# Attention probabilities turned by a product with a diagonal tile of reciprocal sums, in a three-block float32 program

### What does this kernel compute?

```python
# first block: a chunk of 64 queries sees itself and the 8 chunks before it
scores = jnp.einsum('bcqhd,bckhd->bhcqk', qc, kb) * (Dh ** -0.5) + bias[None, :, None, :, :]
scores = jnp.where(valid[None, None, :, None, :], scores, -1e30)
probs = jax.nn.softmax(scores, axis=-1)
out = jnp.einsum('bhcqk,bckhd->bcqhd', probs, vb)
# second block: a window of 128 keys to either side, with a sink value in the softmax
# third block: a neighbourhood of 8 x 16 positions on a grid
s = s + bias
p = jax.nn.softmax(s.reshape(B, N_HEADS, GRID_W, kh * KW), axis=-1)
out = jnp.einsum("bhwij,bhiwjd->bhwd", p, v_win)
```

### Which lines change?

VectorE no longer scales the probabilities. It multiplies the identity tile (128 x 128) by the column of reciprocals, once for each head and step, and TensorE multiplies each probability tile, as the stationary operand, by this diagonal tile in an ordinary product, so that the transposed tile comes out scaled. The number of products is that of the transposes. In local attention one reciprocal serves both heads. In band and near attention a memset of one column, with its wait, stands once ahead of the eight steps instead of in each. The band attention's loop over pairs of head pairs is written out, on each engine. Buffers for the diagonal tiles are added.

```diff
--- before.py
+++ after.py
@@ -35,8 +35,8 @@
 class Buffers:
 
 
-    def __init__(self, q_t, k_t, v_tok, v_t, scores, probs, probs_t, total, bias):
-        self.q_t, self.k_t, self.v_tok, self.v_t, self.scores = q_t, k_t, v_tok, v_t, scores
+    def __init__(self, q_t, k_t, v_tok, v_t, scores, probs, inverse, probs_t, total, bias):
+        self.q_t, self.k_t, self.v_tok, self.v_t, self.scores, self.inverse = q_t, k_t, v_tok, v_t, scores, inverse
         self.probs, self.probs_t, self.total, self.bias = probs, probs_t, total, bias
 
 
@@ -181,16 +181,16 @@
         next_sum = at("next_sum", 24, [P, TOK])
         out_rows = at("out_rows", 24, [P, KT, TOK])
 
-        def attention_buffers(base, kib, probs_kib, bias_kib, bias_width):
+        def attention_buffers(base, kib, probs_kib, inverse_kib, bias_kib, bias_width):
             return Buffers(
                 q_t=at(base + "q_t", kib, [P, TOK]), k_t=at(base + "k_t", kib + 4, [P, TOK]),
                 v_tok=at(base + "v_tok", kib + 8, [P, TT, P]), v_t=at(base + "v_t", kib + 12, [P, TOK]),
                 scores=at(base + "scores", kib + 12, [P, 2, 640]),
                 probs_t=at(base + "probs_t", kib + 17, [P, 2, 2, 5, P]),
                 total=at(base + "att_sum", kib + 27, [P, TOK]), probs=at(base + "probs", probs_kib, [P, 2, 2, 640]),
-                bias=at(base + "bias", bias_kib, [P, 2, bias_width]))
-
-        band = attention_buffers("band_", 88, 152, 190, ATT_BIAS_1)
+                inverse=at(base + "inverse", inverse_kib, [P, 2, 2, P]), bias=at(base + "bias", bias_kib, [P, 2, bias_width]))
+
+        band = attention_buffers("band_", 88, 152, 162, 190, ATT_BIAS_1)
         att_hi = at("att_hi", 120, [P, 4, TOK], F32R)
         att_lo = at("att_lo", 136, [P, 4, TOK], F32R)
 
@@ -246,7 +246,7 @@
         mix_hi = at("mix_hi", 176.6875, [P, TOK], F32R)
         mix_lo = at("mix_lo", 120, [P, TOK], F32R)
 
-        local = attention_buffers("local_", 120, 151, 182.25, 3 * P)
+        local = attention_buffers("local_", 120, 151, 196.125, 182.25, 3 * P)
         local.q_t = at("local_queries", 124, [P, TOK])
         local.k_t = conv_in[:, 1, 4:TOK + 4]
         window_scores = at("window_scores", 190, [P, 2, 2, 392])
@@ -262,7 +262,7 @@
         near = Buffers(
             q_t=at("near_q_t", 140.625, [P, TOK]), k_t=at("near_k_t", 144.625, [P, TOK]),
             v_tok=at("near_v_tok", 148.625, [P, TT, P]), v_t=at("near_v_t", 156.625, [P, TOK]), scores=None,
-            probs=at("near_probs", 152.625, [P, 2, 2, 640]), probs_t=at("near_probs_t", 162.625, [P, 2, 2, 5, P]),
+            inverse=at("near_inverse", 197.625, [P, 2, 2, P]), probs=at("near_probs", 152.625, [P, 2, 2, 640]), probs_t=at("near_probs_t", 162.625, [P, 2, 2, 5, P]),
             total=at("near_att_sum", 172.625, [P, TOK]), bias=None)
         near_bias = at("near_bias", 188.625, [P, 2, 2, 576])
         near_hi = at("near_hi", 176.625, [P, TOK], F32R)
@@ -724,8 +724,9 @@
 
                 def turn(bank, side, c, at):
                     w = min(P, count - c * P)
-                    return pe.transpose(turned[bank][0:w, at * P:(at + 1) * P],
-                                        a.probs[:, p % 2, side, ahead + c * P:ahead + c * P + w], ident[:, :])
+                    return pe.matmul(turned[bank][0:w, at * P:(at + 1) * P],
+                                     a.probs[:, p % 2, side, ahead + c * P:ahead + c * P + w],
+                                     a.inverse[:, p % 2, side, :], start=True, stop=True)
 
                 for side in range(2):
                     pe.wait_ge(p_ready, t.next("p_ready"))
@@ -790,15 +791,14 @@
                     ins.then_inc(acc_free[s] if side else first_scored, 1)
 
             def norm_probs(p):
-                count, own = keys(p)[1], 8 * (p % 2)
+                own = 8 * (p % 2)
                 for side in range(2):
                     dve.wait_ge(exp_done, t.next("exp_done"))
-                    ch.link(dve.reciprocal(small[:, own + 4 + side:own + 5 + side],
-                                           small[:, own + 2 + side:own + 3 + side]))
-                    ch.sync()
-                    probs = a.probs[:, p % 2, side, 1:1 + count]
-                    dve.tensor_scalar(probs, probs, small[:, own + 4 + side:own + 5 + side], None, ALU.mult)\
-                       .then_inc(p_ready, 1)
+                ch.link(dve.reciprocal(small[:, own + 4:own + 6], small[:, own + 2:own + 4]))
+                ch.sync()
+                for side in range(2):
+                    dve.tensor_scalar(a.inverse[:, p % 2, side, :], ident[:, :], small[:, own + 4 + side:own + 5 + side],
+                                      None, ALU.mult).then_inc(p_ready, 1)
 
             for p in range(TT + 1):
                 if p < TT:
@@ -814,8 +814,6 @@
                 else:
                     table = bias_of(p)[:, :, 0:count]
                 slots = [await_acc(dve, t) for _ in range(2)]
-                ch.link(dve.memset(small[:, 60:61], 3e38))
-                ch.sync()
                 for side, s in enumerate(slots):
                     dve.tensor_tensor_reduce(
                         out=a.probs[:, p % 2, side, 0:count] if a.scores is None else a.scores[:, side, 0:count],
@@ -824,14 +822,15 @@
                         accum_out=small[:, side:side + 1]).then_inc(acc_free[s], 1)
 
             def norm_probs(p):
-                count = keys(p)[1]
                 for side in range(2):
                     dve.wait_ge(exp_done, t.next("exp_done"))
                     ch.link(dve.reciprocal(small[:, 4 + side:5 + side], small[:, 2 + side:3 + side]))
                     ch.sync()
-                    probs = a.probs[:, p % 2, side, 0:count]
-                    dve.tensor_scalar(probs, probs, small[:, 4 + side:5 + side], None, ALU.mult).then_inc(p_ready, 1)
-
+                    dve.tensor_scalar(a.inverse[:, p % 2, side, :], ident[:, :], small[:, 4 + side:5 + side], None,
+                                      ALU.mult).then_inc(p_ready, 1)
+
+            ch.link(dve.memset(small[:, 60:61], 3e38))
+            ch.sync()
             for p in range(TT + 1):
                 if p >= 1:
                     norm_probs(p - 1)
@@ -923,38 +922,29 @@
 
         def att1_tensor(pe, t):
             feature_pair(pe, t, expect_parts(t, KT))
-            with t.loop(2, acc0=20, acc1=20, block=6, p_ready=32, turned_copied=40, hi_ready=2, lo_ready=2):
-                for _ in range(2):
-                    projections_tensor(pe, t)
-                    att_tensor(pe, t, band, keys_1)
-                    feature_block(pe, t)
-                    t.next("hi_ready")
-                    t.next("lo_ready")
+            for _ in range(HEAD_PAIRS):
+                projections_tensor(pe, t)
+                att_tensor(pe, t, band, keys_1)
+                feature_block(pe, t)
+                t.next("hi_ready")
+                t.next("lo_ready")
 
         def att1_scalar(act, t, ch):
             ch.reset()
-            with t.loop(2, acc0=20, acc1=20, turned_full=40, pv_done=4, hi_ready=2, lo_ready=2) as i:
-                for q in range(2):
-                    act.dma_start(band.bias[:, :, :], bias_1[bass.ds(2 * i + q, 1)].rearrange("a p s k -> p (a s) k"))\
-                        .then_inc(bias_in, 16)
-                    qkv_scalar(act, t, band)
-                    att_scalar(act, t, ch, band, keys_1)
-                    split_hi(act, t, band.total[:, :],
-                             att_hi[:, bass.ds(2 * i + q, 1), :].rearrange("p a n -> p (a n)"))
-                    t.next("lo_ready")
-                ch.reset()
+            for n in range(HEAD_PAIRS):
+                act.dma_start(band.bias[:, :, :], bias_1[n]).then_inc(bias_in, 16)
+                qkv_scalar(act, t, band)
+                att_scalar(act, t, ch, band, keys_1)
+                split_hi(act, t, band.total[:, :], att_hi[:, n, :])
+                t.next("lo_ready")
 
         def att1_vector(dve, t, ch):
             ch.reset()
-            with t.loop(2, acc0=20, acc1=20, exp_done=32, bias_in=2, hi_ready=2, lo_ready=2) as i:
-                for q in range(2):
-                    pass_acc(t, 4)
-                    dve.wait_ge(bias_in, t.next("bias_in") * 16)
-                    att_vector(dve, t, ch, band, keys_1)
-                    where = bass.ds(2 * i + q, 1)
-                    split_lo(dve, t, band.total[:, :], att_hi[:, where, :].rearrange("p a n -> p (a n)"),
-                             att_lo[:, where, :].rearrange("p a n -> p (a n)"))
-                ch.reset()
+            for n in range(HEAD_PAIRS):
+                pass_acc(t, 4)
+                dve.wait_ge(bias_in, t.next("bias_in") * 16)
+                att_vector(dve, t, ch, band, keys_1)
+                split_lo(dve, t, band.total[:, :], att_hi[:, n, :], att_lo[:, n, :])
 
 
 
```

### What did one profiled run look like?

One profiled execution on the slowest core, in us unless ns is written; L12 is line 12 of the kernel. 1 busy time (PEld: TensorE's weight loads), 2 busy tenths in 40 slices (PEclk: granted clock), 3 DMA queues, 4 the chain that ended last, 5 costly groups with the idle time before them and its releaser, 6 DMA issues.

```text
span 3626.3 us, 42139 instructions
## 1 busy us (share of the span) xinstructions
PE 3476.9 (96%) x17032; PEld 2779.7 (77%) x17032; DVE 1734.7 (48%) x2080; ACT 797.5 (22%) x1170; POOL 1201.5 (33%) x534
## 2 busy tenths in 40 slices
PE   7999999989999999989999999999999999999997
PEld 5767877778888888777876678888888877777675
DVE  4323433352323323588866642332322368888835
ACT  4433100020000000332234430000000141343452
POOL 2222344323433433233321033343343414332222
PEclk9999999999999999999999999999999999999998
DMA  2111211111111111122111011111111101111111
GB/s 95 39 36 38 93 47 46 47 34 47 46 52 46 46 52 46 35 66 82 59 34 33 23 41 52 47 46 51 47 46 58 47 18 59 59 59 56 46 35 64
DMA packets 52164, 178.98 MB, mean 49 GB/s; under 512 B 5728, under 2 KB 6368, under 8 KB 52064
## 3 DMA queue, kind: packets, MB, share of 16 engines
q1 hardware_dynamic: 38016, 138.43, 11.7%
q10 hardware_dynamic: 14048, 39.10, 3.2%
HBM read 172.79 MB, written 4.72 MB: 49 GB/s over the span
## 4 chain that ended last, share of the span: by engine, by line
PE 85%; DVE 8%; ACT 3%; issue 3%; POOL 1%; DMA 0%; ACTq 0%; DVEq 0%; POOLq 0%
PE acc L390 70%; PE acc L408 4%; PE acc L751 2%; PE acc L727 2%; PE acc L427 2%; PE acc L716 2%; DVE rstd L614 1%; PE acc L474 1%; DVE normed L660 1%; DVE conv_slots L1740 1%; DVE x_lo L489 0%; PE acc L499 0%; DVE h L904 0%; POOL w_lo L2067 0%; DVE window_scores L784 0%
## 5 line engine op out<-in xcount | busy, mean ns | idle before, releaser
L2053 POOL TENSOR_TENSOR w_hi<-raw,zero 128x1024 fp32r<-128x1024 f32 x264 | 516.8, 1958 | 2368.5 <-PE acc L390 1662.8
L390 PE MATMUL acc<-x_hi,w_hi 128*128 128x512 f32 x2512 | 778.4, 391 | 5.7 <-POOL w_lo L2067 3.1
L390 PE MATMUL acc<-x_lo,w_hi 128*128 128x512 f32 x2512 | 774.3, 389 | 0.0
L390 PE MATMUL acc<-x_hi,w_lo 128*128 128x512 f32 x2512 | 774.0, 389 | 0.0
L2067 POOL TENSOR_TENSOR w_lo<-raw,w_hi 128x1024 fp32r<-128x1024 f32 x262 | 678.3, 2589 | 20.5
L904 DVE TENSOR_TENSOR h<-h,acc 128x1024 f32<-128x1024 f32 x312 | 380.7, 1221 | 555.1 <-PE acc L390 555.0
L390 PEld LDWEIGHTS acc<-x_hi,w_hi 128*128 128x128 f32 x2512 | 470.0, 188 | 106.7 <-POOL w_lo L2067 4.8
L390 PEld LDWEIGHTS acc<-x_lo,w_hi 128*128 128x128 f32 x2512 | 472.0, 188 | 98.7
L390 PEld LDWEIGHTS acc<-x_hi,w_lo 128*128 128x128 f32 x2512 | 471.8, 188 | 98.5
L1171 DVE TENSOR_TENSOR hid<-act_g,acc 128x1024 f32<-128x1024 f32 x44 | 53.7, 1221 | 570.8 <-PE acc L390 554.7
L484 ACT ACTIVATE hid_hi<-hid 128x1024 fp32r<-128x1024 f32 x44 | 46.7, 1061 | 909.2 <-DVE hid L1171 909.2
(11 more groups left out here) (335 smaller groups left out, 4053.8 us busy)
## 6 DMA issues: line engine op xcount, KB each, us to landing
raw<-blocks SPq DMA_DIRECT2D x264, 512.0 KB, 3.4
near_bias<-bias ACTq DMA_DIRECT2D x16, 512.0 KB, 4.0
h<-x_t ACTq DMA_DIRECT2D x8, 512.0 KB, 8.7
h<-x_t ACTq DMA_DIRECT2D x1, 4096.0 KB, 15.3
q_past<-q_dram ACTq DMA_DIRECT2D x8, 512.0 KB, 5.4
w_own<-r_dram ACTq DMA_DIRECT2D x8, 512.0 KB, 6.5
out_t<-out_rows ACTq DMA_DIRECT2D x8, 512.0 KB, 3.0
band_bias<-bias ACTq DMA_DIRECT2D x4, 640.0 KB, 3.9
```

Source lines behind the costliest of these rows:

```text
L390: ins = pe.matmul(acc[s][:, c], w[:, slot, tile, :], part[:, c], start=(n == 0 and m == 0), stop=(n == last and m == 2))
L2053: pool.tensor_tensor(hi, whole, nothing, ALU.add).then_inc(hi_split, 1)
```

### How long did it take before?

| | us |
|---|---|
| time, median of 3 runs | 3627.7 (3627.1 to 3630.4) |
| the profiled execution | 3628.0 |
| its span | 3626.3 |
| TensorE matmul busy | 3476.9 (96%) |
| TensorE weight load busy | 2779.7 (77%) |
| VectorE busy | 1734.7 (48%) |
| ScalarE busy | 797.5 (22%) |
| GpSimd busy | 1201.5 (33%) |

### What did the forecast say?

The prediction took TensorE to bound the three attentions for most of their steps. It added 77 us for 704 tiles and took back 23 us, giving +54 us and 3681 us, with a range of 3660 to 3702 us.

### Did it help?

Slower: a run takes 1.9% more time than it did.

The changed kernel took 3696.9 us (median of 4 runs, 3695.3 to 3697.1), against 3627.4 us for the kernel before on the same chip (3625.1 to 3630.4). The ratio is 1.0189, 95% interval 1.0177 to 1.0201: 69.5 us slower. The prediction said 3681 us, with a range of 3660 to 3702.

The account below looks back on a forecast made before the run.

Parts of the forecast that it names:

- TensorE bounds the three attentions, and what is added there shows: Band, local and near attention: TensorE works nearly back to back, waiting on VectorE only 8.0, 4.1 and 8.8 us.
- A transpose leaves one record on TensorE, and a plain float32 product of the same tile two, so that each tile costs 0.11 us more: Turning of probabilities in the three attentions: 704 tiles at 0.11 us more each, adding 77 us.
- Some 23 us come back, of them 18 us as waits on VectorE: Three attentions: 18 us of TensorE's 20.9 us of waits on VectorE vanish, and some 5 us come from elsewhere.
- The remaining 5 us of the 23: Some 5 us gained from waits on ScalarE's copies of turned tiles, hidden by longer turning, and from the written-out loop.
- The forecast of +54 us: Whole kernel: 77 us added on TensorE less 23 us taken back, slower by 1.5%; chance 0.94 for slower by over 0.2%.
- TensorE's mean granted clock: Early band steps: a lowered clock makes added products cost more, a busier TensorE may regain it sooner; neither counted.
- A shorter VectorE chain adds to what is given back: Three attentions: 128-column scaling instead of up to 640, no memset each step, helping the 20.9 us of waits nearly vanish.
- The loop written out: Band attention's loop over pairs of head pairs: a gain within the some 5 us shared with waits on ScalarE's copies.
- The strongest way to the other side: Turning: diagonal products pass at one record a tile, nothing added, about 3608 us; chance of faster by over 0.2% was 0.04.

### Why the direction was right, and which term was mis-sized

**TensorE bounds the three attentions, and what is added there shows: right.** The span grew by 68.9 us, and the stages from the first to the last turning of probabilities in each attention grew by as much within 2 us (+23.0, +16.1 and +31.5 us in band, local and near). TensorE was busy 78.9 us longer.

**A transpose leaves one record on TensorE, and a plain float32 product of the same tile two, so that each tile costs 0.11 us more: right, and it is the main cause of the slowdown.** The 704 tiles went from 704 to 1408 records. The prediction put this at 77 us; TensorE's busy time rose by 78.9 us, or 0.112 us a tile. In a full band step ten tiles went from 1.12 to 2.31 us. That 77 came so near is in part luck: the prediction's two figures, 0.229 and 0.112 us, differ by 0.117, which makes 82 us, and it set a row of TensorE's products beside one of its weight loads. With the transpose put back into the changed kernel, and all else kept, the time fell from 3696.9 to 3620.9 us. With the product alone put into the kernel before, multiplying by the identity tile while VectorE still scaled, it rose from 3628.2 to 3697.5 us. The page "TensorE: Matmul & The Clock Gate" of the Trainium skill, section Terms, says that transpose mode is four times faster for float32. Here, weight loads included, the factor is 2.31 / 1.12 = 2.1 per tile, and the measurement decides.

**Some 23 us come back, of them 18 us as waits on VectorE: this term was mis-sized.** The prediction let nearly all of the 20.9 us vanish for which TensorE waited on VectorE. Only 6.1 us did, and 14.8 us stayed. The sum of waits in the three stages told how long TensorE waited, and not where. The waits inside the steps went away (mostly 0.2 to 0.3 us each, 4.8 us in all); most of them stood before scores, where a longer turning now runs while VectorE reads the scores before. The other 16.1 us stood at the start of each pair of heads, and of these 14.8 stayed. The largest is 1.85 us before the second scores of a near pair, now 1.79 us. No tile is turned in that interval, and no probabilities are scaled, so the change takes out only the memset of 0.06 us. In local attention the first turning of a pair waits for VectorE's scaling, and making a diagonal tile in its place shortened that wait from 0.72 to 0.65 us. The remaining 5 us of the 23 were for waits on ScalarE's copies of turned tiles and for the written-out loop. The former fell by 2.6 us (1.3 + 3.1 + 1.5 = 5.9 us before, 2.1 + 1.2 = 3.3 us after), the latter gave nothing. So 8.7 us came back and not 23. The prediction's 77 us less 8.7 us are 68.3 us; 69.5 were measured. The forecast of +54 us was short by 15.5 us, of which 14.3 us are what it gave back too much. TensorE's mean granted clock, of which the prediction counted nothing, hardly moved (0.986 and 0.987).

**A shorter VectorE chain adds to what is given back: not borne out.** VectorE lost 50.6 us of busy time, but the kernel that kept this work and had only the product in place of the transpose was as fast, 3697.5 against 3696.9 us. TensorE's waits on VectorE summed to 15.3 us there and to 14.8 us in the changed kernel, so the longer turning alone took 5.6 of the 6.1 us. With the transposes kept, all other parts of the change together are worth 7.3 us (3628.2 to 3620.9 us). But these waits did not shrink there either (21.6 against 20.9 us), so that gain is not the one the prediction described, and where most of it comes from is open.

**The loop written out: counted among the gains, and worth nothing.** With only the band attention's loop written out, the kernel took 3628.3 us, 0.9997 (0.9987 to 1.0007) of the time before.

**The strongest way to the other side, that a product with a diagonal tile passes in one record: it didn't happen in plain float32.** Such a product can be had by writing the probabilities and the diagonal tiles as float32r, which rounds them. The turning then had one record for each tile and took 1.19 us for ten. That kernel took 3653.8 us, and not the 3620.9 us of the changed kernel with the transpose put back. TensorE ran at 1.2 GHz for longer in two of the three attentions, and the mean granted clock of the program was 0.977 against 0.986; in the third, where both had the full clock, the two kernels took the same (149.1 and 149.0 us from first to last turning).

### What carries over to other kernels?

A transpose on TensorE and an ordinary product with a diagonal matrix have the same operands and the same shape, but in float32 they weren't the same price here: look at the count of records of a known product in the trace before folding a scaling into a transpose. Here work that moved from an engine with slack onto the bounding engine was paid almost in full (78.9 us of busy time, 69.5 us of time). The waits that seem to pay for such a move have to be looked up one by one: those inside the steps, where the new work runs, went, and those at the start of each pair stayed. A gain from relieving the other engine has to be tied to a wait that the relief shortens; here it was worth 0.6 us, within the noise, once the turning was longer.

### What did the runs show of the hardware?

- A plain float32 product of 128 x 128 with 128 x 128 leaves two records and took 0.23 us in back-to-back use at full clock (2.31 us for ten). A transpose took 0.11 us (1.12 us for ten), and a float32r product of the same shape 0.12 us (1.19 us for ten), each in one record. The page "FP8 and Floating Point Precision" of the Trainium skill, section TensorE Precision Notes, says that true float32 goes through the array in four passes; the trace shows two records for a product, and the time only as their sum.
- After a fall of the granted clock, the time until it came back differed between two kernels that began a near pair with the same 2.81 busy us in 6. With transposes in float32 the clock was then at 0.55 for 6 us and back at 1.00 after that; with float32r products in their place it was at 0.50 for 12 us and at 0.68 for 6 more, though TensorE was busy for all of the 18 us. The fall cost some 6 us in that pair (42.4 us, against 36.2 us for the same pair at full clock in the kernel with transposes).
- A similar start did not always lead to a fall: the float32r kernel's first near pair had 2.92 busy us in 6 and kept 1.00. These runs don't show what decides it.
